# The values' product by blocks of keys, placed behind the first quarter of the next panel

### What does this kernel compute?

```python
# a: 12 heads of 64, keys and values shared by three, a window of 128 back, a sink in the denominator
p = exp(q @ k.T * d**-0.5 + bias - m);  ya = (p / (p.sum(-1) + exp(sink - m))) @ v
# b: 12 heads of 64, causal over all 512 tokens, a decay from forget gates
yb = softmax(q @ k.T * d**-0.5 + c_q - c_k, causal) @ v
# c: 4 heads of 128 over 256 memory tokens (keys, values made early, kept in HBM)
yc = softmax(q @ mk.T * d**-0.5) @ mv
ua = (ya * silu(za)) @ w_branch_a          # the same for b and c
y = sigmoid(g0) * ua + sigmoid(g1) * ub + sigmoid(g2) * uc
return x + y @ w_out
```

### What does the change do?

The matmuls of the values' product go by blocks of keys and take all queries of that block at once, instead of one matmul for each block of queries and of keys; `probs_t` is laid out so that these columns stand side by side. For a and b heads the product moves from the end of the window to beat 1 of the next one. The context's product and z (VectorE, and ScalarE's exponential of z) move from `s == 0` to `s == 1`. The c heads' keys and values get tiles of their own.

```diff
+        k_c = sb("k_c", [P, MEM], F32, at_x2 + 58 * KB)
+        v_c = sb("v_c", [P, 2, P], F32, at_x2 + 59 * KB)
...
-        probs_t = sb("probs_t", [P, 2, 10 * P], F32, at_x2 + 22 * KB)
-        neg_c = sb("neg_c", [P, 2, T], F32, at_x2 + 32 * KB)
+        probs_t = sb("probs_t", [P, 2, 13, P], F32, at_x2 + 22 * KB)
+        neg_c = sb("neg_c", [P, 2, T], F32, at_x2 + 40 * KB)
...
+        APART = {"b": 3, "a": 3, "c": 4}
+
+        def turned_blocks(kind, slot, n):
+
+            first = KEY0[kind][n] // P
+            at = n + APART[kind] * first
+            count = LEN[kind][n] // P
+            return probs_t[:, slot, at:at + APART[kind] * (count - 1) + 1:APART[kind], :]
+
+        def key_columns(kind, kb):
+
+            last = {"b": NB - 1, "a": min(kb + 1, NB - 1), "c": NB - 1}[kind]
+            first = 0 if kind == "c" else kb
+            at = first + APART[kind] * kb
+            return first, slice(first * P, (last + 1) * P), slice(at, at + last + 1 - first)
...
         def pe_values(pe, at):
...
-            for p in range(NB):
-                ks = [p] if at.heads == 1 else [2 * p, 2 * p + 1]
-                pe.wait_ge(turned_copied, (at.base + (ks[-1] + 1 + COPIES)).value())
-                n = block_of(at.kind, ks[0])[1]
-                count = LEN[at.kind][n] // P
-                for kb in range(count):
-                    o = OFF[at.kind][n] + kb * P
-                    for slot in range(at.heads):
-                        rows = rows_of(at.kind, slot)
-                        mm = nc.tensor.matmul(ctx_out[rows, n * P:(n + 1) * P], v_n[:, KEY0[at.kind][n] // P + kb, rows],
-                                              probs_t[:, slot, o:o + P], start=kb == 0, stop=kb == count - 1)
-                        if p == NB - 1 and kb == count - 1:
-                            mm.then_inc(pv_done, 1)
+            seen = 0
+            for kb in [0, 1] if at.kind == "c" else [2, 3, 1, 0]:
+                first, queries, columns = key_columns(at.kind, kb)
+                blocks_of = range(NB) if at.kind == "c" else [NB - 1 - n for n in range(first, NB)]
+                needed = at.heads * (max(blocks_of) + 1)
+                if needed > seen:
+                    pe.wait_ge(turned_copied, (at.base + (needed + COPIES)).value())
+                    seen = needed
+                for slot in range(at.heads):
+                    rows = rows_of(at.kind, slot)
+                    start, stop = kb == (0 if at.kind == "c" else 2), kb == (1 if at.kind == "c" else 0)
+                    mm = nc.tensor.matmul(ctx_out[rows, queries], (v_c if at.kind == "c" else v_n)[:, kb, rows], probs_t[:, slot, columns, :],
+                                          start=start, stop=stop, skip_group_check=at.kind != "c")
+                    if stop:
+                        mm.then_inc(pv_done, 1)
...
             def before(beat):
+                if beat == 1 and w.before is not None and w.before.kind != "c":
+                    pe_values(pe, w.before)
...
-            if at and at.kind != "c":
-                pe_values(pe, at)
...
         def act_window(act, w):
...
-                if s == 0 and w.prev == "z":
+                if s == 1 and w.prev == "z":
                     act.wait_ge(z_made, (w.prev_n + 1).value())
                     nc.scalar.activation(z_exp[:, :], z_t[:, :], ACT.Exp, scale=-1.0).then_inc(z_exp_ready, 1)
...
         def dve_window(dve, w):
...
-                if s == 0 and w.before is not None:
+                if s == 1 and w.before is not None:
                     dve_context(dve, w.before)
...
-                if s == 0 and w.prev == "z":
-                    dve.wait_ge(w_used, t.value())
+                if s == 1 and w.prev == "z":
+                    dve.wait_ge(w_used, w.t.value())
                     nc.vector.tensor_tensor(z_t[:, :], before[:, :], r_both[:, :], ALU.mult).then_inc(z_made, 1)
...
         def pool_window(pool, w):
...
-                pool.wait_ge(pv_done, (n + 24 + ONE).value())
-                pool.dma_start(k_t[:, :MEM], mkv_store[n.pick(), :, :].rearrange("a p t -> p (a t)")).then_inc(k_loaded, 16)
-                pool.dma_start(v_n[:, :2, :].rearrange("p b d -> p (b d)"),
+                if n.c:
+                    pool.wait_ge(pv_done, (n + 24 + ONE).value())
+                pool.dma_start(k_c[:, :], mkv_store[n.pick(), :, :].rearrange("a p t -> p (a t)")).then_inc(k_loaded, 16)
+                pool.dma_start(v_c[:, :, :].rearrange("p b d -> p (b d)"),
```

More of the change, by code:

```diff
@@ L549, in pe_scores @@
                 rows, width, k0 = rows_of(at.kind, slot), LEN[at.kind][n], KEY0[at.kind][n]
+                keys = k_c if at.kind == "c" else k_t
                 if p < 2:
@@ L554, in pe_scores @@
                 nc.tensor.matmul(attend_bank(k)[:, :width], q_t[rows, n * P:(n + 1) * P],
-                                 k_t[rows, k0:k0 + width], start=True, stop=True).then_inc(score_full, 1)
+                                 keys[rows, k0:k0 + width], start=True, stop=True).then_inc(score_full, 1)
         def pe_turn(pe, at, p):
@@ L648, in act_turned @@
                 act.wait_ge(turned_full, (at.base + (k + 1)).value())
-                o, width = OFF[at.kind][n], LEN[at.kind][n]
-                nc.scalar.activation(probs_t[:, slot, o:o + width], attend_bank(k)[:, :width], ACT.Copy).then_inc(turned_copied, 1)
+                to, source = turned_blocks(at.kind, slot, n), attend_bank(k)[:, :LEN[at.kind][n]].rearrange("p (b q) -> p b q", q=P)
+                nc.scalar.activation(to, source, ACT.Copy).then_inc(turned_copied, 1)
         def act_window(act, w):
```

### What does the profiler show before the change?

One profiled execution on the slowest core, in us unless ns is written; L12 is line 12 of the kernel. 1 busy time (PEld: TensorE's weight loads), 2 busy tenths in 40 slices (PEclk: granted clock), 3 DMA queues, 4 the chain that ended last, 5 costly groups with the idle time before them and its releaser, 6 DMA issues.

```text
span 2144.3 us, 35680 instructions
## 1 busy us (share of the span) xinstructions
PE 2114.5 (99%) x12168; PEld 1835.5 (86%) x12168; DVE 1638.5 (76%) x2684; ACT 920.1 (43%) x1581; POOL 76.9 (4%) x145
## 2 busy tenths in 40 slices
PE   7899999999999999999999999999999999999999
PEld 6788888788887999999998888888787888888999
DVE  6887877775667888888886666666868776777887
ACT  6434454433335444444444444444545444223433
POOL 0000000000000000000000000000000000010000
PEclk9999999999999999999999999999999999999999
DMA  9766432565544343343333222222222223665543
GB/s 381 266 243 234 178 96 97 208 219 191 177 144 132 123 144 128 121 142 131 119 105 119 89 88 88 88 90 87 70 81 78 89 89 121 205 213 181 193 142 109
DMA packets 85935, 310.76 MB, mean 145 GB/s; under 512 B 9765, under 2 KB 12213, under 8 KB 77505
## 3 DMA queue, kind: packets, MB, share of 16 engines
q1 hardware_dynamic: 71568, 258.24, 35.6%
q0 software_dynamic: 11520, 46.68, 6.2%
q10 hardware_dynamic: 2738, 4.47, 0.6%
HBM read 284.41 MB, written 24.94 MB: 144 GB/s over the span
## 4 chain that ended last, share of the span: by engine, by line
PE 83%; DVE 6%; ACT 3%; DVEq 3%; DMA 2%; issue 1%; ACTq 0%
PE bank L425 18%; PE bank L427 18%; PE bank L426 18%; PE bank L1172 9%; PE bank L1174 9%; PE bank L1173 9%; DVE w_lo L419 2%; ACT w_hi L409 1%; PE bank L554 1%; PE bank L585 1%; DMA w_raw<-stream 1%; DMA front_raw<-stream 1%; PE bank L567 1%; DVEq L414 1%; ACT probs L637 1%
## 5 line engine op out<-in xcount | busy, mean ns | idle before, releaser
L425 PE MATMUL bank<-x_hi,w_hi 128*128 128x512 f32 x2000 | 789.1, 395 | 3.6 <-ACTq L1357 1.2
L427 PE MATMUL bank<-x_hi,w_lo 128*128 128x512 f32 x2000 | 779.1, 390 | 0.0
L426 PE MATMUL bank<-x_lo,w_hi 128*128 128x512 f32 x2000 | 778.6, 389 | 0.0
L419 DVE TENSOR_TENSOR w_lo<-w_raw,w_hi 128x512 fp32r<-128x512 f32 x468 | 324.2, 693 | 315.6 <-ACT w_hi L409 286.6
L409 ACT ACTIVATE w_hi<-w_raw 128x512 fp32r<-128x512 f32 x468 | 295.9, 632 | 572.4 <-PE bank L427 477.0
L425 PEld LDWEIGHTS bank<-x_hi,w_hi 128*128 128x128 f32 x2000 | 375.4, 188 | 94.4 <-issue 8.9
L1172 PE MATMUL bank<-x_hi,pw_hi 128*128 128x256 f32 x1568 | 444.0, 283 | 0.8 <-issue 0.7
L1173 PE MATMUL bank<-x_lo,pw_hi 128*128 128x256 f32 x1568 | 443.7, 283 | 0.0
L1174 PE MATMUL bank<-x_hi,pw_lo 128*128 128x256 f32 x1568 | 443.7, 283 | 0.0
L427 PEld LDWEIGHTS bank<-x_hi,w_lo 128*128 128x128 f32 x2000 | 375.4, 188 | 79.6
L426 PEld LDWEIGHTS bank<-x_lo,w_hi 128*128 128x128 f32 x2000 | 375.7, 188 | 75.4 <-issue 0.2
(11 more groups left out here) (214 smaller groups left out, 1840.5 us busy)
## 6 DMA issues: line engine op xcount, KB each, us to landing
w_raw<-stream SPq DMA_DIRECT2D x234, 512.0 KB, 3.7
pw_raw<-stream SPq DMA_DIRECT2D x112, 512.0 KB, 4.6
wmod<-w_mod_rows SPq DMA_DIRECT2D x32, 1024.0 KB, 6.7
front_raw<-stream SPq DMA_DIRECT2D x16, 1024.0 KB, 9.0
wmod<-w_mod_rows POOLq DMA_DIRECT2D x16, 1024.0 KB, 5.2
sig_store<-logits POOLq DMA_DIRECT2D x45, 256.0 KB, 2.5
sig_back<-sig_store SPq DMA_DIRECT2D x8, 768.0 KB, 5.9
gate_sig<-sig_store SPq DMA_DIRECT2D x7, 768.0 KB, 5.8
```

Of the source, the lines that this page charges most:

```text
L419: nc.vector.tensor_tensor(w_lo[:, q, :], raw_quarter(s), w_hi[:, q, :].bitcast(F32), ALU.subtract).then_inc(lo_ready, 1)
L425: nc.tensor.matmul(bank_ap[:, :tokens], hi, x_hi[:, kx, :], start=start, stop=False)
L426: nc.tensor.matmul(bank_ap[:, :tokens], hi, x_lo[:, kx, :], start=False, stop=False)
L427: return nc.tensor.matmul(bank_ap[:, :tokens], lo, x_hi[:, kx, :], start=False, stop=stop)
```

### How fast was the old version?

| | before |
|---|---|
| time, median of three | 2146.92 us |
| span of the profiled execution | 2144.3 us |
| TensorE busy | 2114.5 us (99%) |
| VectorE busy | 1638.5 us (76%) |
| ScalarE busy | 920.1 us (43%) |
| granted TensorE clock, mean | 1.000 |
| values' product (L585) | 472 matmul passes, 1199.3 to 1787.2 us |

### Did it help?

The edit cost 0.59% of the run time.

The changed kernel takes 2158.99 us (median of five, 2157.53 to 2160.62) against 2146.92: ratio 1.0059, 95% interval 1.0047 to 1.0070. It is 12 us slower; 2150 was predicted. The profiled execution spans 2157.4 us, 13.1 more than before; 1.1 us of that lies ahead of the attention and is not of the change.

A forecast was written before the change was run, and what follows sets the result against it. TensorE was taken to set the time throughout, busy 2114.5 of 2144.3 us. A 4 us gain against 7.2 us of stalls left a net loss of 3.2 us: 2150 us predicted, range 2141 to 2157.

The forecast's parts named there:

- the first stall: Second pair's turn of probabilities on TensorE waits for its normalization: about 0.6 us in two a windows, 1.5 in four.
- The gain: Values' product on TensorE: its wait for copies goes, matmuls get wider, fewer changes to them and back; put at 4 us.
- the values' wait that goes: Ahead of the values' product, TensorE idled 2.7 us for the copies of the turned probabilities; this wait goes.
- six times 0.4: In each of six a pairs, 28 passes took 2.08 us where 28 x 0.06 is 1.7: about 0.4 us each.
- about 1: Values' product on TensorE: about 1 us gained by wider matmuls and fewer changes to them and back.
- The other side: VectorE's other idle time takes up the delay, no turn waits, the 4 us stay a gain: 2143 us; no separate chance.

### Why was the prediction wrong?

The main cause of the 12 us is one place in ScalarE's order, and it acts in the windows that compute the sliding-window (a) heads. In step 1, the second quarter of a window, the exponential of z stands ahead of the first four exponentials of the scores, and z is now made by VectorE behind its reading of these scores. So ScalarE waited with scores ready: 2.91 us in one window, where the first exponential began 3.45 us after its maximum was there. With nothing but that exponential put behind those of the scores, the changed kernel took 2140.93 us instead of 2158.99.

- **The mechanism was foreseen, and the first stall too.** The prediction said that z, once behind the scores, would delay the scores' exponentials by 3 us, and that TensorE's turns (transposes) of probabilities would wait for it: 0.6 us in each of two a windows and 1.5 in each of four, 7.2 in all. In the profile after, four turns waited 1.8 us each, 7.3 in all; for the two windows that were put at 0.6 the list of waits shows none.
- **The term that was mis-sized is the loss.** The 7.2 us of these stalls were entered as all that the new order costs. Moving context and z cost 15.9 us on top of the rest of the change (2158.99 - 2143.11), and 21.6 us when moved alone (2167.91 - 2146.35); the kernel before differed by 0.6 us between the two sessions.
- **The step that failed** is the premise: TensorE sets the time throughout, and the other engines only have to hand over in time. By it a delay costs what one turn waits, and is over after that. But in the run of a windows VectorE and ScalarE need longer than TensorE. With context and z as before and the rest of the change kept, VectorE's once-a-window result `plain` came 29.44 us after the one before it, while TensorE began its turns 27.85 us apart. In these windows VectorE waits for ScalarE's rounded weights (`w_hi`) and ScalarE for VectorE's z, so a wait added in that round lengthens each window. VectorE waited 4.18 us for `w_hi` after the change and 1.46 with the order mended, 2.72 less; the window was 31.95 and 29.25 us long, 2.70 less, with 23.6 us of work on VectorE in both. All six a windows grew, by 2.1 to 2.7 us each, also the two that were put at 0.6.
- **Two costs were left out.** The queries, made by VectorE at the end of a window, came late too: the scores waited for them three times, 3.2 us, where with context and z put back they waited 1.4. And after two of the four waits of 1.82 us the granted clock fell to the lower level for part of a stretch of 10 us (mean 0.83), an estimated 1.7 us each. With the turns' 7.3 these are 12.5 of the 15.9 us; the other 3.4 were not taken apart.
- **The gain came near its figure in part by luck.** It was put at 4 us, for the values' wait that goes and the wider matmuls. The terms named for it, 2.7 us, six times 0.4 and about 1, add up to 6.1 and not to 4. With context and z put back and the rest of the change kept, the kernel took 2143.11 us against 2146.35, 3.2 us. The wider matmuls gave next to nothing: a b pair's 40 passes took 2.34 us, the 16 wider ones 2.30. The Trainium skill, "TensorE: Matmul & The Clock Gate", section "Wait — 56ns, not 53.3ns?", puts a fixed cost of about 2.5 ns on each matmul; 24 fewer would save an estimated 0.06 us, and the trace's 0.04 is near that.
- **The other side came by a way that was named only in part.** The prediction gave 2143 us if no turn waited, and the kernels without turns waiting took 2140.93 and 2143.11. But idle time of VectorE did not take up the delay in the changed kernel: an idle engine that waits for another one in the same round has no room.

### What carries over to other kernels?

When an operation is moved later on one engine, look at what stands behind its consumer on the other engine. On an engine that works in order, a consumer that is in no hurry but waits early holds up everything behind it; moving it back there as well turned 12 us of loss into 5 us of gain. Before a delay is written off against an engine's idle time, compare the period of its round with the bounding engine's, window by window: with context and z put back, VectorE, at 80% busy (23.68 of 29.44 us), and ScalarE, waiting for each other, took 29.44 us where TensorE took 27.85. Changes that are made as one should be priced one by one: here one part was worth 3 us and the other cost 16.

### What was not expected of the hardware?

A single wait of 1.82 us was followed twice in the profile by TensorE at its lower clock (starts of 0.42 instead of 0.23 us), and twice by no fall. The wait thus cost about as much again where the clock fell. With context and z moved and nothing else, the values' product waited 2.0 us four times, and again the clock fell after two of the four. In the kernel with the order mended, without such waits, the clock stayed at 1.00 throughout the attention.
